# A layer norm folded into the next projection, and an odd stage reordered under its own matmuls

**Profile.** How to read it: one execution, slowest core, us unless ns; L and a number is a source line. 1 busy time by engine, 2 the same in 40 slices (tenths; PEclk the granted TensorE clock), 3 DMA queues, 4 the chain that set the end, 5 groups by cost and what they waited for, 6 DMA issues and landing times.

```text
span 2639.1 us, 51324 instructions
## 1 busy us (share of the span) xinstructions
PE 2441.2 (93%) x20534; PEld 2279.2 (86%) x20534; DVE 1472.7 (56%) x1695; ACT 991.0 (38%) x1117; POOL 87.0 (3%) x169
## 2 busy tenths in 40 slices
PE   4999998888979999999999799679899999999996
PEld 3778871577979999999999799569799999999996
DVE  3677777556665454445455644666654544444556
ACT  2233330344354344343343444233543443443433
POOL 0000013230000000000000000000000000000000
PEclk8999995888989999999999899879899999999998
DMA  7788779787535555555544354324355455455451
GB/s 284 256 311 311 267 196 267 249 262 262 177 136 200 209 199 203 186 204 200 208 181 176 128 203 175 128 77 176 113 182 183 175 182 183 175 182 184 175 182 75
DMA packets 99715, 515.98 MB, mean 196 GB/s; under 512 B 12824, under 2 KB 21048, under 8 KB 52512
## 3 DMA queue, kind: packets, MB, share of 16 engines
q1 hardware_dynamic: 88992, 467.90, 50.2%
q0 software_dynamic: 10624, 46.72, 5.4%
HBM read 508.17 MB, written 18.95 MB: 200 GB/s over the span
## 4 chain that ended last, share of the span: by engine, by line
PE 83%; DVE 8%; DMA 3%; ACT 2%; issue 2%; SPq 0%; POOL 0%; POOLq 0%; ACTq 0%; DVEq 0%
PE psa L414 25%; PE psa L415 24%; PE psa L416 24%; DVE wlo L1320 2%; DMA page<-in_cmp 2%; PE psa L577 2%; PE psm L450 1%; ACT whi L946 1%; PE psm L770 1%; PE psa L749 1%; DMA kbuf<-in_selk 1%; DVE yacc L1815 1%; PE psm L602 1%; DVE page L1336 1%; PE psa L602 1%
## 5 line engine op out<-in xcount | busy, mean ns | idle before, releaser
L1320 DVE TENSOR_TENSOR wlo<-wraw,whi 128x2048 fp32r<-128x2048 f32 x356 | 816.2, 2293 | 934.6 <-ACT whi L946 934.4
L414 PE MATMUL psa<-xhi,whi 128*128 128x264 f32 x3632 | 1050.4, 289 | 57.8 <-DVE xlo L1811 23.3
L946 ACT ACTIVATE whi<-wraw 128x2048 fp32r<-128x2048 f32 x356 | 681.5, 1914 | 1116.3 <-PE psa L416 1114.9
L415 PE MATMUL psa<-xlo,whi 128*128 128x264 f32 x3632 | 1041.0, 287 | 0.0
L416 PE MATMUL psa<-xhi,wlo 128*128 128x264 f32 x3632 | 1036.3, 285 | 0.0
L414 PEld LDWEIGHTS psa<-xhi,whi 128*128 128x128 f32 x3632 | 692.4, 191 | 95.0 <-issue 84.4
L415 PEld LDWEIGHTS psa<-xlo,whi 128*128 128x128 f32 x3632 | 692.5, 191 | 0.1
L416 PEld LDWEIGHTS psa<-xhi,wlo 128*128 128x128 f32 x3632 | 690.9, 190 | 0.0
L414 PE MATMUL psa<-hhi,whi 128*128 128x264 f32 x2048 | 582.6, 284 | 0.0
L415 PE MATMUL psa<-hlo,whi 128*128 128x264 f32 x2048 | 582.1, 284 | 0.0
L416 PE MATMUL psa<-hhi,wlo 128*128 128x264 f32 x2048 | 580.1, 283 | 0.0
(11 more groups left out here) (351 smaller groups left out, 1214.2 us busy)
## 6 DMA issues: line engine op xcount, KB each, us to landing
wraw<-in_w SPq DMA_DIRECT2D x356, 1024.0 KB, 4.8
page<-in_cmp SPq DMA_DIRECT2D x128, 384.0 KB, 4.8
kbuf<-in_selk SPq DMA_DIRECT2D x64, 192.0 KB, 5.5
kbuf<-in_selk POOLq DMA_DIRECT2D x64, 192.0 KB, 5.6
vbuf<-in_selv SPq DMA_DIRECT2D x64, 192.0 KB, 3.9
vbuf<-in_selv POOLq DMA_DIRECT2D x64, 192.0 KB, 4.0
o_win<-in_win POOLq DMA_DIRECT2D x8, 1533.0 KB, 7.7
kbuf<-in_wink SPq DMA_DIRECT2D x8, 768.0 KB, 6.6
```

The lines of the kernel that those rows point to most:

```text
L414: mm(out, wh, hi[:, k, :], start=(k == 0), stop=False)
L415: mm(out, wh, lo[:, k, :], start=False, stop=False)
L946: A(whi[:, p % 2, :], wraw[:, p, :], ACT.Copy).then_inc(s.hi_ready, 1)
L1320: V.tensor_tensor(wlo[:, p % 2, :], wraw[:, p, :], whi[:, p % 2, :].bitcast(F32), ALU.subtract).then_inc(s.lo_ready, 1)
```

**Old kernel.**

| | before |
|---|---|
| time, median of 3 runs | 2644.81 us (2643.64 to 2649.97) |
| the profiled execution, its time | 2640.75 us |
| its span | 2639.1 us |
| TensorE matmul busy | 2441.2 us (93%) |
| VectorE busy | 1472.7 us (56%) |
| ScalarE busy | 991.0 us (38%) |
| chain that ended last, by engine | PE 83%, DVE 8%, DMA 3%, ACT 2%, issue 2% |
| HBM | 508.17 MB read, 18.95 MB written, 200 GB/s over the span |

**Reference program.**

```python
x = layer_norm(ALPHA * x + mixer(x), g, b)              # four norms in all
x = layer_norm(ALPHA * x + square(relu(x @ w1)) @ w2, g, b)

def odd_mixer(x, ...):
    h = x @ w_in                                        # 2048 -> 512 + 1536 + 1536
    pin, uv = split(h, [POOL_CH])
    u, v = split(gelu(uv), 2)
    y_pool = pool_mix(concatenate([pool_prev, pin]), ...)   # window means, then a 128x128 product per group
    vn = layer_norm(v) per group of 384 channels
    y_sgu = u * (tril(sgu_w) @ vn + sgu_b)
    return concatenate([y_pool, y_sgu]) @ w_out
```

**Change tried.** For the first three norms the data of the next projection is no longer normalised before the matmuls. A preliminary mean (of 8 of the 16 tiles) is taken off, the gain is multiplied in while the data is split into high and low part, and two columns are appended to each tile: gain and bias. So a group has 266 columns, and its banks hold, beside W'(g z), the sums W'g and W'b. VectorE evicts each bank as (mean x W'g + bank) x rstd, and ScalarE adds W'b as the bias of its activation. The sums of the rows (`total_hook`) run in the second piece of the next group, and mean and root are made between its splits (`spread_root`). The normalised row itself is still needed for the residual and is made a quarter at a time one group later (`whole`). In the MLP, relu, square and the high part run on ScalarE in a row, and VectorE evicts the first bank ahead of the next split. The odd input groups run as pool, v, u (the host puts the weights in that order); pooling, v's norm, the mixing and the evictions are spread over these groups in VectorE's queue, with TensorE's part in hooks between banks. The last norm keeps its form.

```diff
+        xhi = new("xhi", [128, KT, NT + 2], F32R)
+        xlo = new("xlo", [128, KT, NT + 2], F32R)
...
+            pool.wait_ge(s.z_tot, 2)
...
+            def group(G, hi, lo, xbase=None, hooks=None, w=NT):
...
-                            last = mm(out, wl, hi[:, k, :], start=False, stop=(k == KT - 1))
+                            out = psa[:, n, 0:w]
+                            mm(out, wh, hi[:, k, 0:w], start=(k == 0), stop=False)
+                            mm(out, wh, lo[:, k, 0:w], start=False, stop=False)
...
+            def shift_hook(L):
 
                 def hook(p, n):
                     if p == 0 and n == 3:
-                        pe.wait_ge(s.ln_sum, L + 1)
-                        mm(psm[:, 0, 0:NT], ones, s1[:], start=True, stop=True).then_inc(s.ln_mean, 1)
+                        pe.wait_ge(s.z_sum, L + 1)
+                        mm(psm[:, 0, 0:NT], ones, s1[:], start=True, stop=True).then_inc(s.z_mean, 1)
                 return hook
 
-            def norm(L):
-
-                pe.wait_ge(s.ln_part, L + 1)
+            def total_hook(L):
+
+                def hook(p, n):
+                    if p == 1 and n == 1:
+                        pe.wait_ge(s.z_part, L + 1)
+                        mm(psm[:, 0, 0:NT], ones, s1[:], start=True, stop=True)
+                        mm(psm[:, 1, 0:NT], ones, s2[:], start=True, stop=True).then_inc(s.z_tot, 1)
+                return hook
...
-                with pe.Fori(0, 3) as f:
+                group(G0, xhi, xlo, (s.x_ready, xbase), total_hook(L - 1), WX)
+                with pe.Fori(1, 4) as g:
+                    group(G0 + g, xhi, xlo, None, None, WX)
...
-                    group(G0 + 24 + g, hhi, hlo)
-                group(G0 + 31, hhi, hlo, None, mean_hook(L))
-                norm(L)
+                if L == 1:
+                    group(G0 + 29, hhi, hlo)
+                    group(G0 + 30, hhi, hlo, None, shift_hook(L))
+                    group(G0 + 31, hhi, hlo)
...
+            def pool_hook(p, c):
+
+                if p == 0 and c == 3:
+                    pe.wait_ge(s.pool_d, 4)
+                    pe.wait_ge(s.vcopied, 9)
+                    for g in range(4):
+                        last = mm(psm[:, g, 0:NT], pw[:, g, :], pd[:, g, :], start=True, stop=True)
+                    last.then_inc(s.pool_mm, 1)
...
+            def mix_hook(p, c):
+
+                i = 4 * (p - 2) + c
+                if not 0 <= i < 6:
+                    return
+                if i == 0:
+                    pe.wait_ge(s.wst_done, 1)
+                    pe.wait_ge(s.vn_done, 1)
+                    pe.wait_ge(s.cat_src, 16)
+                    for n in range(12):
+                        last = nc.tensor.transpose(psm[:, 2, 8 * n:8 * n + 8], vsam[:, 128 * n:128 * n + 128], ident[0:NB, 0:NB])
+                    last.then_inc(s.sgs_tr, 1)
+                mixing(2 * i)
+                mixing(2 * i + 1)
+
+            for n in range(3):
+                group(G_OIN + 2 + n, xhi, xlo, None, v_hook(n), WX)
...
-                group(G, xhi, xlo)
-            group(G_OOUT + 3, xhi, xlo, None, mean_hook(2))
-            norm(2)
+            group(G_OOUT + 1, xhi, xlo)
+            group(G_OOUT + 2, xhi, xlo, None, shift_hook(2))
...
+            def fold(L):
+
+                G2 = (G_MLP0, G_OIN, G_MLP1)[L] - 2
+                G3, Gn = G2 + 1, G2 + 2
+
+                def high(k0):
+                    act.wait_ge(s.z_cent, 4 * L + 4)
+                    for k in range(k0, k0 + 4):
+                        A(xhi[:, k, 0:NT], yacc[:, k, :], ACT.Identity, scale=gain(L, k)).then_inc(s.z_hi, 1)
...
+                A(xhi[:, :, NT:NT + 2], Pm("ln", 32 * L, 32 * L + 32).rearrange("p (a k) -> p k a", a=2), ACT.Copy).then_inc(s.z_edge, 1)
...
+            def spread_root(L, Gn):
+
+                split(Gn, 2)
+                root((2, 3, 6)[L], rstd[:])
+                split(Gn, 3)
+
+            def whole(L, i, dst, done):
+
+                act.wait_ge(s.z_norm, 4 * L + i + 1)
+                for k in range(4 * i, 4 * i + 4):
+                    ins = A(dst[:, k, :], yacc[:, k, :], ACT.Identity, scale=alph[:, 32 * L + k:32 * L + k + 1],
+                            bias=alph[:, 32 * L + 16 + k:32 * L + 17 + k])
+                    if done is s.x_fin:
+                        ins.then_inc(done, 1)
+                if done is not s.x_fin:
+                    ins.then_inc(done, 1)
...
+            def hidden(G, g, m, hb, first=None):
+
+                later_with(G, first)
+                split(G + 1, 0)
+                for n in range(4):
+                    if n == 1:
+                        split(G + 1, 1)
+                    act.wait_ge(s.ev_done, hb + (28 if hb > 64 else 0) + 4 * m + n)
+                    A(stage[:, n, :], stage[:, n, :], ACT.Relu, bias=gb[:, n, 1:2]).then_inc(s.relu_done, 1)
+                    act.wait_ge(s.relu_done, hb + 4 * m + n)
+                    A(stage[:, n, :], stage[:, n, :], ACT.Square).then_inc(s.sq_done, 1)
+                    act.wait_ge(s.sq_done, hb + 4 * m + n)
+                    A(hhi[:, bass.ds(4 * g + n, 1), :], stage[:, n:n + 1, :], ACT.Copy).then_inc(s.hh_done, 1)
...
+                        dve.wait_ge(s.y_init, 4 * y)
+                    add_group(G0 + g, g)
+                    dve.wait_ge(s.bank_free, 4 * (G0 + g) + 4)
+                    group_sum(g, g == 0, s.z_sum if g else None)
+                    split(G0 + g + 1, 1)
+
+                split(G2, 2)
+                dve.wait_ge(s.z_mean, L + 1)
+                step(V.tensor_scalar(mean[:], psm[:, 0, 0:NT], 1.0 / (8 * 128), None, ALU.mult))
+                for i in range(4):
...
+                def low(k0):
+                    for k in range(k0, k0 + 4):
+                        dve.wait_ge(s.z_hi, KT * L + k + 1)
+                        V.scalar_tensor_tensor(xlo[:, k, 0:NT], yacc[:, k, :], Pm("ln", 32 * L + k, 32 * L + k + 1),
+                                               xhi[:, k, 0:NT].bitcast(F32), ALU.mult, ALU.subtract).then_inc(s.x_ready, 1)
+                split(G3, 2)
...
+                low(4)
+                split(Gn, 0)
+                low(8)
+                for n in range(4):
+                    dve.wait_ge(s.bank_done, 4 * G3 + n + 1)
+                    V.tensor_tensor(yacc[:, 12 + n, :], psa[:, n, 0:NT], yacc[:, 12 + n, :], ALU.add).then_inc(s.bank_free, 1)
+                split(Gn, 1)
+                dve.wait_ge(s.bank_free, 4 * G3 + 4)
+                pair = sq[:, 4:6, :]
+                step(V.tensor_tensor(pair, yacc[:, 12:14, :], yacc[:, 14:16, :], ALU.add))
+                step(V.tensor_tensor(sq[:, 4, :], sq[:, 4, :], sq[:, 5, :], ALU.add))
+                step(V.tensor_tensor(s1[:], s1[:], sq[:, 4, :], ALU.add))
...
+            def spread_root(L, Gn):
+
+                split(Gn, 2)
+                dve.wait_ge(s.z_tot, L + 1)
+                step(V.tensor_scalar(mean[:], psm[:, 0, 0:NT], -1.0 / D, None, ALU.mult))
+                step(V.tensor_tensor(rstd[:], mean[:], mean[:], ALU.mult))
+                step(V.scalar_tensor_tensor(rstd[:], psm[:, 1, 0:NT], 1.0 / D, rstd[:], ALU.mult, ALU.subtract))
+                inverse_root(V.tensor_scalar(rstd[:], rstd[:], EPS, None, ALU.add), rstd[:])
+                split(Gn, 3)
+
+            def evict(G, n, count):
+
+                dve.wait_ge(s.bank_done, 4 * G + n + 1)
+                V.tensor_copy(gb[:, n, :], psa[:, n, NT:NT + 2]).then_inc(s.gb_done, 1)
+                dve.wait_ge(s.gb_done, count)
+                V.scalar_tensor_tensor(stage[:, n, :], mean[:], gb[:, n, 0:1], psa[:, n, 0:NT], ALU.mult, ALU.add).then_inc(s.bank_free, 1)
+                dve.wait_ge(s.bank_free, 4 * G + n + 1)
+                V.tensor_tensor(stage[:, n, :], stage[:, n, :], rstd[:], ALU.mult).then_inc(s.ev_done, 1)
+
+            def whole(L, i):
+
+                v = yacc[:, 4 * i:4 * i + 4, :]
+                step(V.tensor_tensor(v, v, along(mean, 4), ALU.add))
+                V.tensor_tensor(v, v, along(rstd, 4), ALU.mult).then_inc(s.z_norm, 1)
...
+            def hidden(G, g, m, hb, first=None):
+
+                later_with(G, first)
+                dve.wait_ge(s.hid_ready, hb + 4 * m)
+                for n in range(4):
+                    if n == 1:
+                        split(G + 1, 0)
+                    evict(G, n, hb + (28 if hb > 64 else 0) + 4 * m + n)
+                split(G + 1, 1)
+                for n in range(4):
+                    dve.wait_ge(s.hh_done, hb + 4 * m + n)
+                    V.tensor_tensor(hlo[:, bass.ds(4 * g + n, 1), :], stage[:, n:n + 1, :],
+                                    hhi[:, bass.ds(4 * g + n, 1), :].bitcast(F32), ALU.subtract).then_inc(s.hid_ready, 1)
+
...
+            def v_norm(i):
+
+                n, v = v_part(i)
+                c = 384 * (i % 4)
+                step(V.scalar_tensor_tensor(v, v, bst[0:n, i, 6:7], lng[0:n, c:c + 384], ALU.subtract, ALU.mult))
```

(226 more changed lines are left out.)

389 lines of the change are left out of this document (198 added, 191 removed).

**Effect.** The edit saved 3.5% of the run time.

The changed kernel takes 2553.2 us (median of 4 runs, 2549.91 to 2556.41) against 2644.22 us for the kernel before (4 runs, the three of the start and one on the same chip as the changed kernel): ratio 0.9649, 95% interval 0.963 to 0.9669, 91.0 us less.

A forecast was written before the change was run, and what follows sets the result against it. TensorE was taken to bound the kernel wherever it is fed, so time comes only from where it starves. 75 + 26 - 6.9 - 5 - 3 = 86 us off 2644.8 us gave about 2560 us, range 2540 to 2588 us.

The forecast's parts named there:

- The norms: Idle at three norms nearly all goes: middle 26.7 us, the other two 24 us each (estimate), together about 75 us.
- The odd stage: Behind the odd input projection, 1650 to 1750 us: 41 us idle, 15 us of stall kept, 26 us saved.
- The two columns: Two columns added in 39 groups of 192 matmuls: 0.1211 x 2/264 x 7488 = 6.9 us lost.
- The evictions: MLP input groups: two VectorE passes of about 0.43 us per bank beside four splits of 2.29 us; little loss.
- The way to slower: Evictions and gain copies delay splits in 39 wider groups by 3 us or more, 117 us; about 2676 us; slower 0.04.

**Why the prediction was right, and which terms were off.**

The prediction gave 2560 us (2540 to 2588) and the kernel took 2553.2 us. The main cause of the gain is that TensorE no longer stands still at three norms: these stretches, two groups each, take 73.6 us less (72.29 to 48.96 us, 75.84 to 48.84 us and 72.28 to 48.99 us), of 85.5 us between the two profiled executions. When the sums of the rows and the root were put back in front of the next group, with all else of the fold kept, 48.3 us of the 73.6 us were lost again, TensorE waited 13.5 us a norm, and the kernel took 2608.65 us. The other 25.3 us stayed won. The trace points to the steps behind the sums, centring, scaling and splitting of the tiles, which the folded data no longer needs before its first matmul: TensorE waited 34.9 us behind the sums in the kernel before, and 13.6 us in that run. For the sums it waited 16.2 and 26.9 us, so 10.6 us of the 25.3 us are seen as waits, and the rest was not taken apart.

The steps of the prediction, one by one:

- The norms. It took 75 us of idle time away and gave 5 us back for sums inside running groups and 3 us for the root, 67 us net. Measured: 73.6 us net, which also bears the wider groups there. Against plain groups (23.29 us each before, 23.55 and 23.70 us after) the three norms had cost 80.7 us and still cost 5.0 us, so the prediction took away somewhat too little and gave back somewhat too much. The mechanism was right. TensorE's waits at the three norms shrank from 51.1 us to 1.7 us and the clock stayed at 1.00, where it had been 0.79 and 0.84 around the middle norm.
- The odd stage. It counted 41 us of idle and kept 15 us, since pooling, norm and gate are still one VectorE queue, so 26 us. Measured: seven groups in 197.06 us instead of 226.41 us, 29.3 us, which already bears 7 x 0.41 = 2.9 us for the columns of its own groups, with 11.0 us of idle left and a lowered clock worth some 8.6 us. The term was some 6 us too small. It counted idle time alone; the clock around it, 0.94, 0.50 and 0.71 before and 0.83, 0.94 and 0.80 now, is in neither side of it. That one VectorE queue is the reason for what is left was right in part: leaving out 4.8 us of VectorE's work ahead of the last input group's third split took away a wait of 2.5 us there and shortened the last input group and the first output group from 72.1 to 66.1 us, but 5.2 of these 6.1 us came back through the clock. Moving the mixing products from between the banks to behind the group changed these two groups by 1.3 us only. The waits that the trace shows at the output group are 2.5 us for a low part of the gate's output and 4.4 us for a split that ScalarE starts only when the last low part is there; whether moving that split ahead would win them was not tried.
- The two columns. This term was mis-sized: 0.1211 us x 2/264 for 7488 matmuls, 6.9 us. A wide group takes 23.70 us instead of 23.29 us, and 39 of them cost 16.0 us. The prediction scaled by the number of columns alone. With 264 columns and the rows still 266 elements apart a group took 23.55 us, and with the rows 264 apart 23.29 us, so 0.15 of the 0.41 us are the two columns (5.9 us for 39 groups, against 6.9 forecast), and 0.26 us comes from how the rows lie in memory, which the prediction put at nothing. The output projections, which have only 264 columns, pay for the layout too: of the 1.2 and 0.9 us that they lost, 0.8 and 0.5 us are won back with the rows 264 apart.
- The evictions. It counted two passes of about 0.43 us a bank and said that the split behind them still comes in time. Measured: 0.15, 0.49 and 0.43 us, VectorE busy for 107 of 200 us in the MLP instead of 97 us, and not one wait of TensorE for a split in an MLP group. The way to slower that the prediction named, splits late by 3 us in each of 39 groups, did not come about.

Between the two profiled executions the gain was 85.5 us, against 86 us forecast, and that it is so close is luck. A norm term (67 us net against 73.6) and an odd term (26 against some 32 ahead of its columns) that were 7 and 6 us too small stood against a column term that was 9 us too small, 2.1 us lost in the output projections and 4.4 us in the even stage, which differs by more than that from one execution to the next (286.0 to 301.4 us for one stretch of it); 1.8 us were won at the end. The medians, 91.0 us apart, hold in addition what the executions of one kernel differ by (2549.91 to 2556.41 us).

**What to carry to other kernels.**

A norm in front of a matmul can be paid behind it: centre roughly, fold in the gain, and apply mean and root at eviction; what counts is that sums and root then run under matmuls and that the split tiles are ready before them. Laying work under matmuls does not always pay: the last input group and the first output group took 72.1 us with the mixing laid under the input group and 70.9 us with it behind, and either way they end with the same turns of VectorE and ScalarE. And before columns are appended to a streamed operand, its row distance should be measured as well as its width.

**What the runs showed of the hardware.**

The rate of a stream of 128x128 matmuls at clock 1.00 depends on how the rows of the streamed operand lie in memory. As the mean over a group (the group's time over 192), 264 columns took 0.1213 us with rows of 1056 bytes and 0.1227 us with rows of 1064 bytes; 266 columns took 0.1234 us with rows of 1064 bytes and 0.1242 us with rows of 1088 bytes. The two columns alone are 0.8 ns (0.15 us over 192 matmuls). With rows of 1088 bytes and 264 columns the second group of the even output projection took 0.1206 us and that of the odd one 0.1228 us, from the same two tiles, so the layout is not the whole of it, and what else decides stays open. The Trainium skill's page "SBUF — State Buffer" (section "Door 1: The DMA port swizzle") speaks of lines of 16 bytes, with a penalty for each step to a new line. By that rule rows of 1088 bytes, a whole number of lines, should do no worse than rows of 1064 bytes, which are half a line off every second time. Here they did worse (0.1242 against 0.1234 us), and the measurement decides.
